# Masked mLSTM keys laid in pairs over both partition halves, and a later order of the side transfers in the first merge part

**Profile.** One profiled execution on the slowest core, in us unless ns is written; L12 is line 12 of the kernel. 1 busy time (PEld: TensorE's weight loads), 2 busy tenths in 40 slices (PEclk: granted clock), 3 DMA queues, 4 the chain that ended last, 5 costly groups with the idle time before them and its releaser, 6 DMA issues.

```text
span 2382.4 us, 29650 instructions
## 1 busy us (share of the span) xinstructions
PE 1822.7 (77%) x10264; PEld 1012.4 (42%) x10264; DVE 1526.2 (64%) x3510; ACT 999.3 (42%) x2544; POOL 665.5 (28%) x608
## 2 busy tenths in 40 slices
PE   7987799888697688888888887677666666666665
PEld 5765786566696455555554343331111111111110
DVE  3138353388454777776788876677766676666754
ACT  3231223211344455656545654445443444343443
POOL 0014000000000343344433344443433443434431
PEclk9989889899798899999999898886766776767766
DMA  5241522232753799999999999999999999999996
GB/s 162 75 124 39 159 62 73 72 100 82 248 169 107 308 415 414 415 416 415 414 408 413 406 410 419 418 419 418 417 422 421 420 407 421 421 417 420 413 416 273
DMA packets 168139, 741.27 MB, mean 311 GB/s; under 512 B 16001, under 2 KB 46789, under 8 KB 94136
## 3 DMA queue, kind: packets, MB, share of 16 engines
q0 software_dynamic: 82944, 604.02, 61.4%
q1 hardware_dynamic: 85048, 135.40, 17.0%
HBM read 719.55 MB, written 16.66 MB: 309 GB/s over the span
## 4 chain that ended last, share of the span: by engine, by line
DMA 39%; PE 14%; ACT 8%; DVE 5%; issue 2%; POOL 0%; ACTq 0%; POOLq 0%; DVEq 0%
DMA lower<-in_experts,upper 38%; PE bank L2364 8%; PE bank L1895 6%; DVE lower L2212 3%; DMA upper<-in_experts,upper 1%; ACT upper L2287 1%; ACT upper L2283 1%; ACT L2280 1%; PE bank L1892 1%; ACT upper L2280 1%; ACT L2266 1%; ACT upper_w_split L1689 0%; DVE upper_w_split L1774 0%; PE bank L2334 0%; DVE upper L2212 0%
## 5 line engine op out<-in xcount | busy, mean ns | idle before, releaser
L2364 PE MATMUL bank<-lower,upper 64*64 64x512 f32 x4016 | 711.5, 794 | 351.3 <-ACT upper L2287 350.1
L2212 DVE SCALAR_TENSOR_TENSOR lower<-lower 128x1024 f32<-128x1024 f32 x502 | 614.3, 1224 | 339.5 <-DMA lower<-in_experts,upper 338.3
L2140 POOL DMA_INDIRECT lower<-in_experts,upper x502 | 548.1, 1092 | 796.7 <-PE bank L2364 767.7
L1895 PEld LDWEIGHTS bank<-upper_x_split,upper_w_split 128*128 128x128 f32 x2688 | 394.2, 203 | 191.1 <-issue 106.5
L1895 PE MATMUL bank<-upper_x_split,upper_w_split 128*128 128x320 f32 (+1 forms) x2688 | 436.9, 319 | 49.9 <-DVE upper_w_split L1774 38.7
L2364 PEld LDWEIGHTS bank<-lower,upper 64*64 64x64 f32 x4016 | 128.4, 159 | 813.4 <-ACT upper L2287 776.1
L2280 ACT ACTIVATE upper<-upper 128x1 f32<-128x1 f32 x576 | 115.7, 201 | 617.4 <-DVE lower L2212 525.9
L2140 POOL DMA_INDIRECT upper<-in_experts,upper x74 | 80.6, 1090 | 717.8 <-DVE upper L2194 577.6
L271 PE MATMUL bank<-upper_w_split,upper_x_split 128*128 128x512 f32 (+1 forms) x912 | 215.7, 399 | 11.4 <-DVE upper_w_split L253 11.4
L2287 ACT ACTIVATE upper<-lower,upper 128x64 f32<-128x64 f32 x576 | 200.4, 348 | 19.1
L2283 ACT ACTIVATE upper<-upper 128x1 f32<-128x1 f32 x576 | 169.7, 295 | 54.6 <-ACT upper L2280 1.8
(11 more groups left out here) (263 smaller groups left out, 1803.8 us busy)
## 6 DMA issues: line engine op xcount, KB each, us to landing
upper<-in_w_in SPq DMA_DIRECT2D x40, 512.0 KB, 3.7
lower<-in_w_pq SPq DMA_DIRECT2D x64, 256.0 KB
lower<-in_w_in SPq DMA_DIRECT2D x64, 256.0 KB
lower<-in_w_in SPq DMA_DIRECT2D x24, 512.0 KB, 3.6
upper<-in_state_C SPq DMA_DIRECT2D x8, 1024.0 KB, 7.7
out_C_s<-upper SPq DMA_DIRECT2D x16, 512.0 KB, 4.1
lower<-in_experts,upper POOLq DMA_INDIRECT x502, 16.0
lower<-in_x_prompt SPq DMA_DIRECT2D x8, 512.0 KB, 7.8
```

What stands on the lines that cost most here:

```text
L1895: ins = pe.matmul(self.bank(g, j)[:, 0:n], w[:, j * P:(j + 1) * P], self.xs[:, xp, k, 0:n], **flags)
L2140: pool.indirect_dma_start(ring[place(n)], None, I["experts"], bass.IndirectOffsetOnAxis(numbers[:, g, k:k + 1], 0)).then_inc(arrived[place ...
L2212: dve.scalar_tensor_tensor(out=u, in0=u, scalar=1.0, in1=xn2[:, tile_of(g), :], op0=ALU.mult, op1=ALU.mult, accum_out=dots[:, g % 2, k:k + ...
L2364: ins = pe.matmul(sums_of(c)[i][j * QUAD:(j + 1) * QUAD, :], diag[half, n % NDIAG, :], ring[place(n)][half, D + j * GRP:D + (j + 1) * GRP] ...
```

**Starting point.**

| what | value |
|---|---|
| median of 3 runs | 2387.74 us |
| lowest and highest of them | 2383.43 and 2388.71 us |
| time of the profiled execution | 2384.23 us |
| its span in the trace | 2382.4 us |
| mean granted TensorE clock | 0.842 |
| busy: TensorE, VectorE, ScalarE, GpSimd | 77%, 64%, 42%, 28% of the span |
| HBM traffic over the span | 309 GB/s |
| mLSTM core in the trace | 447.7 to about 610 us |
| first merge part | 612.1 to about 777 us |

**Computes.**

```python
def mlstm_chunked(q, k, v, i_pre, logf, C0, n0, m0):
    ...
        wk = jnp.exp(b[..., -1:] - b + ii - m_new[..., None])
        dec = jnp.exp(b[..., -1] + m - m_new)
        C_new = dec[..., None, None] * C + jnp.einsum('bhsd,bhsv->bhdv', ki * wk[..., None], vi)
        n_new = dec[..., None] * n + jnp.einsum('bhs,bhsd->bhd', wk, ki)
...
def hybrid_layer(...):
    ...
    merged = jax.nn.sigmoid(gate_r) * br + jax.nn.sigmoid(gate_m) * bm
    x = x + merged @ w_out
    x = x + peer(rmsnorm(x, norm2_g), w_pq, sub_keys1, sub_keys2, expert_u, expert_v)
```

**Change tried.** In `mlstm`, the values of the sample tokens are copied to partitions 64 to 127 as well, and so are the weighed keys. `kz` then holds four pairs of sequences instead of eight single ones: the even sequence of a pair on the lower 64 partitions, the odd one on the upper. The multiply that writes it covers 128 partitions x 1024 elements instead of 64 x 2048. The 16 products take their operands from the lower or the upper half in turn, and the blocks are numbered anew, so that the two sequences of a pair follow each other. In `merge_first`, the loads of the tokens, the norm row and the keys and the two copies of the late tokens' operands are issued behind the weights of groups 2 to 5 instead of all behind those of group 0.

```diff
-    kz = A.take(NB, DH, at=0)
+    kz = A.take(NB // 2, DH, at=0)
...
+    def sample_block(i):
+
+        return 2 * (i // 4) + i % 2, i // 2 % 2
...
             sp.dma_start(n_rows[0:NB * H, :], I["state_n"]).then_inc(S["small"], 16)
+            sp.dma_start(v[NS:P, NCH], v[0:NS, NCH]).then_inc(S["v_twice"], 16)
...
                     dve.tensor_tensor(of(c, kw, kw_s)[0:n, 2 * half:2 * half + 2], bank[4 + half][0:n, :].rearrange("p (h e) -> p h e", h=2),
                                       bc(of(c, wkd, wkd_s)[0:n, 2 * half:2 * half + 2], n, 2, DH), ALU.mult).then_inc(S["kw"], 1)
+                    if sample:
+                        dve.tensor_tensor(kw_s[NS:P, 2 * half:2 * half + 2], bank[4 + half][0:n, :].rearrange("p (h e) -> p h e", h=2),
+                                          bc(wkd_s[0:n, 2 * half:2 * half + 2], n, 2, DH), ALU.mult).then_inc(S["own"], 1)
+                        chain.n += 1
+                        dve.wait_ge(S["own"], chain.n)
...
-                dve.tensor_tensor(kz[0:NS], mid(kw_s[0:NS, h, :], NB, NS, NB, DH), bc(T["batch_rows"][0:NS], NS, NB, DH),
+                dve.tensor_tensor(kz, mid(kw_s[:, h, :], NB // 2, P, NB // 2, DH), bc(T["batch_pairs"], P, NB // 2, DH),
                                   ALU.mult).then_inc(S["kz"], 1)
...
-                for s in range(NB):
-                    for e in range(2):
-                        dve.wait_ge(S["kv_s"], 2 * NB * h + 2 * s + e + 1)
-                        dve.scalar_tensor_tensor(out=Cs[:, h % 2, s, e], in0=Cs[:, h % 2, s, e],
-                                                 scalar=decB[:, s, h:h + 1], in1=kv_bank(2 * s + e),
-                                                 op0=ALU.mult, op1=ALU.add).then_inc(S["Cs_new"], 1)
+                for i in range(2 * NB):
+                    s, e = sample_block(i)
+                    dve.wait_ge(S["kv_s"], 2 * NB * h + i + 1)
+                    dve.scalar_tensor_tensor(out=Cs[:, h % 2, s, e], in0=Cs[:, h % 2, s, e],
+                                             scalar=decB[:, s, h:h + 1], in1=kv_bank(i),
+                                             op0=ALU.mult, op1=ALU.add).then_inc(S["Cs_new"], 1)
...
                 pe.wait_ge(S["kz"], h + 1)
-                for s in range(NB):
-                    for e in range(2):
-                        i = 2 * s + e
-
-                        if i < 4:
-                            pe.wait_ge(S["C_new"], 2 * H * (h + 1) - 3 + i)
-                        else:
-                            pe.wait_ge(S["Cs_new"], 2 * NB * h + i - 3)
-                        pe.matmul(kv_bank(i), kz[0:NS, s, e * P:(e + 1) * P], v[0:NS, NCH, h, :],
-                                  start=True, stop=True).then_inc(S["kv_s"], 1)
+                pe.wait_ge(S["v_twice"], 16)
+                for i in range(2 * NB):
+                    s, e = sample_block(i)
+                    lanes = slice(s % 2 * NS, (s % 2 + 1) * NS)
+                    if i < 4:
+                        pe.wait_ge(S["C_new"], 2 * H * (h + 1) - 3 + i)
+                    else:
+                        pe.wait_ge(S["Cs_new"], 2 * NB * h + i - 3)
+                    pe.matmul(kv_bank(i), kz[lanes, s // 2, e * P:(e + 1) * P], v[lanes, NCH, h, :],
+                              start=True, stop=True).then_inc(S["kv_s"], 1)
...
                 for u in range(merge.U):
                     merge.load(sp, g, u)
-                if g == 0:
+                if g == 2:
+                    sp.dma_start(yr_last, yrT[:, :, FIRST_TOK:]).then_inc(moved, 16)
+                if g == 3:
+                    sp.dma_start(hm_last, hmT[:, :, FIRST_TOK:]).then_inc(moved, 16)
+                if g == 4:
                     for c in FIRST:
                         sp.dma_start(x1[:, c, :], I["x_prompt"][c * P:(c + 1) * P, :]).then_inc(merge.xin, 16)
+                if g == 5:
                     sp.dma_start(g_row, I["norm2_row"].broadcast_to([P, D])).then_inc(merge.row, 16)
-                    sp.dma_start(yr_last, yrT[:, :, FIRST_TOK:]).then_inc(moved, 16)
-                    sp.dma_start(hm_last, hmT[:, :, FIRST_TOK:]).then_inc(moved, 16)
                     sp.dma_start(keys[:, 0], I["keys1"]).then_inc(moved, 16)
                     sp.dma_start(keys[:, 1], I["keys2"]).then_inc(moved, 16)
```

More of the change, by code:

```diff
@@ L1060, in mlstm @@
              "yturned hm qz kz decm dec_done dec_in n_turned n_in n_out n_out_turned n_out_rows n_col ml "
-             "y_s ys_copied kv_s Cs_new").split()
+             "y_s ys_copied kv_s Cs_new v_twice").split()
     S = {x: sem("p4_" + x) for x in names}
```

**After the run.** The edit hardly moved the run time (-0.27%).

| | before | after |
|---|---|---|
| median | 2388.4 us (20 runs) | 2381.55 us (20 runs) |
| lowest and highest | 2383.43 and 2390.66 us | 2379.36 and 2383.61 us |
| time and span of the profiled execution | 2384.23 and 2382.4 us | 2380.97 and 2379.2 us |
| busy: TensorE, VectorE, ScalarE, GpSimd | 77%, 64%, 42%, 28% | 76%, 64%, 42%, 28% |
| mean granted TensorE clock | 0.842 | 0.839 |

The medians differ by 6.85 us. The ratio is 0.9973, with a 95% interval of 0.9967 to 0.998, which holds gains of 4.8 to 7.9 us. The profiled execution of before took 2384.23 us, near the low end of its runs, so the two traces differ by 3.2 us only. What a trace gives is therefore taken stage by stage, not from the spans.

The account below looks back on a forecast made before the run. Two stretches ahead of the transfer-held expert stage each bound the kernel through their engines' chains. Core gain about 1.5 us plus merge gain 1.6 us make 3.1 us (0.13%): 2384.6 us, range 2379 to 2390 us.

Parts of the forecast that it names:

- The multiply's price: mLSTM core, masked keys on VectorE: a 128 x 1024 multiply costs near 1.2 us instead of 2.27 us, 1.05 us less.
- How much of it shows: mLSTM core: of the 1.05 us cut, 0.80 us shows in three rounds and all in the last, 3.4 us gained.
- The two halves bring TensorE nothing: mLSTM core, sample products: taking halves in turn gains TensorE nothing, as VectorE's state additions set that stretch.
- The second copy of the weighed keys: mLSTM core, ahead of the diagonal TensorE awaits: two more 64 x 512 multiplies cost 1.3 us with waits, all counting.
- The copy of the values ahead of the small loads: mLSTM core: the values' copy goes ahead of the small loads, worth perhaps 0.6 us.
- The merge part: First merge part: the second group's weights no longer wait behind 4 MB of side transfers; TensorE's gap closes, 1.6 us gained.
- The strongest way to the other side: First merge part: 1.28 MB copies delay later weights a few us at groups 3 to 6, about 2394 us; slower chance 0.11.
- The expert stage only began earlier: Expert stage: held by its transfers, it should only begin earlier or later by what the two stretches ahead gain or lose.

**Why the prediction was right on the side and low in size.**

The prediction said that both parts would gain, 1.5 us in the core and 1.6 us in the merge part, 3.1 us together, and that the time would stay within 0.2% of before (chance 0.62). Measured were 6.85 us on the first chip and 5.36 us on a second, ratios of 0.9973 and 0.9977. The time, 2381.55 us, lies inside the range of 2379 to 2390 us; the outcome was the less likely one, faster by over 0.2% (0.27).

**The main cause.** With the mLSTM core's part of the change alone the kernel took 2382.62 us against 2386.12 us, so the core gives 3.5 of 5.4 us. The stage became 3.78 us shorter (164.37 to 160.59 us). The largest piece is the masked keys: the four multiplies took 1.22 us each in place of 2.27 us, and since VectorE works through its list in order and TensorE waits for what stands behind them, 1.05 us came off in each of three of the four rounds, 3.2 us. The other pieces are told below: shorter state additions (1.2 us less), a second copy of the weighed keys (1.7 us more) and shifts of TensorE's clock, which gave 2.15 us back in one round and cost 0.7 us in another and 0.3 us at the end. Together they make the 3.78 us. This split is read from the traces; the narrower multiply was not run by itself. The second part, transfers issued later, alone gave 2384.27 us against the same 2386.12 us, 1.85 us, and 1.86 us on top of the core's part. The stages of the traces account for 3.8 and 1.2 us, 5.0 us together; the further 1.5 us that the first chip showed over the second are not traced to any stage.

**The multiply's price: right.** Forecast near 1.2 us from the two multiplies of 64 x 512 elements, 0.64 us each; measured 1.22 us.

**How much of it shows: 3.4 us forecast; 3.2 us in three of the rounds, and a loss of 0.7 us in one.** The core has four rounds, 0 to 3, and in each TensorE waits for VectorE ahead of the spread of the next chunk's diagonal, the matmuls with which the next scores begin. The prediction let the cut of 1.05 us count up to the 0.80 us for which TensorE stood idle behind the sample outputs, in three rounds, and whole in the last. Two things were off. The 0.80 us was read in round 1 and taken for round 0 too, where the idle time was 2.19 us; it became 1.13 us, so the whole cut showed there. It showed whole in round 3 as well (1.68 us idle before, 0.62 us after), as forecast. But in rounds 1 and 2 the prediction took TensorE's own time as fixed. There both engines start from the same VectorE multiply: behind it TensorE needed 6.88 us for its own work, VectorE 7.68 us to what the spread waits for, and the difference is the 0.80 us. With VectorE's path down to 6.62 us, a TensorE path of 6.88 us would have come in last and only 0.8 us would have shown (an estimate from these rows). What moved was TensorE's path: 5.30 us in round 1, so all 1.05 us showed and the idle time grew to 1.32 us, and 8.39 us in round 2, so the spread came 0.73 us later behind that multiply than before and nothing of the cut showed. The granted clock, in the lines below (stretch and length, busy us of TensorE, its weight loads, VectorE, ScalarE and GpSimd with counts, clock, DMA share, GB/s), was 0.75 in both rounds before, and 1.00 and 0.60 after. The lines are TensorE's stretch in rounds 1 and 2, before and then after.

```profile
504.89:511.77 6.88, 6.87 (x42) 4.15 (x42) 6.88 (x10) 1.28 (x4) 0.00 (x0) 0.75 0.82 265
538.97:545.84 6.87, 6.87 (x42) 4.08 (x42) 6.87 (x10) 1.28 (x4) 0.00 (x0) 0.75 0.92 301
```

```profile
504.53:509.83 5.30, 5.29 (x42) 3.27 (x42) 5.30 (x9) 1.28 (x4) 0.00 (x0) 1.00 0.80 268
537.39:545.78 8.39, 8.39 (x43) 4.88 (x43) 6.47 (x10) 1.28 (x4) 0.00 (x0) 0.60 0.75 247
```

**The two halves bring TensorE nothing: wrong, about 1.2 us.** The 16 additions of a round took 6.69, 6.52, 6.52 and 6.91 us before and 6.36 to 6.37 us after, 1.2 us together. The prediction read this stretch as VectorE's alone; in fact TensorE's 32 passes, two for each product, held it back slightly with their 7.20 to 7.25 us. With all even sequences first and then all odd ones, one change of halves in a round, the passes took 7.08 us in one round and 6.74 us in another, and the additions 6.37 and 6.58 us. The Trainium skill, "TensorE: Matmul & The Clock Gate", section "The mechanism", says that the load of weights overlaps a running matmul only when the row groups differ. The direction agrees with the 7.25 us of passes in one half against 7.08 us with one change; a gain of 1.0 of the 1.2 us from a single change is not what that sentence alone would lead one to expect, and the measurement decides.

**The second copy of the weighed keys: mis-sized, 1.3 us forecast, 1.67 us measured.** The prediction priced them by two multiplies in a row, 1.27 us. With a wait behind each, every one of the now four multiplies of 64 x 512 elements starts 0.71 to 0.72 us behind the one before, so the four take 2.86 us where the two took 1.20 us. The spread of chunk 0, for which TensorE waits, moved by 1.67 us.

**The copy of the values ahead of the small loads: 0.6 us forecast, nothing measured.** TensorE's first products began 3.57 us behind the core's start in both kernels (451.31 - 447.74 and 452.82 - 449.25), and the turn of the state n, which waits for the small loads, followed 2.1 us later in both.

**The clock in the core: not in the prediction, and large in single rounds.** A clock of 1.00 is the 2.4 GHz level all through, and less is a share of time at 1.2 GHz. In round 0 the low stretches mostly went: from the core's start to the additions of round 0 the time changed by -1.54 us, and with the 1.66 us of the second copy and the 1.05 us of the multiply taken off, -2.15 us are left. Three TensorE stretches hold it: 16 score products (3.59 to 2.81 us), the spread of chunk 1 (1.35 to 1.10 us) and eight products behind it (3.37 to 2.21 us). The lines of the first and the last, before and then after:

```profile
467.59 3.59 PE L1448 MATMUL bank<-lower 128*128 128x128 f32 x16
...
481.53 3.37 PE L1489 MATMUL bank<-lower,upper 128*128 128x257 f32 x8
```

```profile
470.77 2.81 PE L1458 MATMUL bank<-lower 128*128 128x128 f32 x16
...
482.66 2.21 PE L1499 MATMUL bank<-lower,upper 128*128 128x257 f32 x8
```

From the additions of round 1 to those of round 2 the time changed by +0.60 us (34.07 to 34.67 us); with 1.05 us of the multiply and 0.15 us of the additions taken off, +1.80 us are left: the 1.05 us of the cut that did not show and some 0.7 us more. Behind the last round +0.31 us are left in the same way; eight matmuls there took 1.12 us at a clock of 0.50 in place of 0.71 us at 1.00. The three sum to about zero, which no step of the prediction foresaw: that the core's gain comes so close to that of four full cuts is luck. The shifts go with the new core, as all five traces with it have round 2 at 34.67 to 34.71 us and all three with the old one 34.07 us; why the clock fell where it did stays open. The wider stretches around the three rounds, before and after (columns as above):

```profile
475.74:491.64 15.90, 12.73 (x67) 8.88 (x64) 12.97 (x31) 4.90 (x11) 0.00 (x0) 0.89 0.00 0
504.24:523.74 19.50, 17.01 (x93) 12.60 (x94) 14.80 (x32) 5.35 (x14) 0.00 (x0) 0.91 0.34 108
537.74:557.74 20.00, 16.94 (x93) 12.48 (x94) 15.30 (x31) 5.28 (x14) 0.00 (x0) 0.91 0.33 106
```

```profile
477.25:493.15 15.90, 13.46 (x83) 9.44 (x80) 14.27 (x37) 5.79 (x14) 0.00 (x0) 1.00 0.00 0
505.75:525.25 19.50, 17.14 (x100) 12.69 (x98) 14.74 (x36) 5.51 (x13) 0.00 (x0) 1.00 0.32 106
539.25:559.25 20.00, 18.95 (x98) 13.39 (x98) 13.51 (x33) 4.88 (x10) 0.00 (x0) 0.88 0.23 76
```

The low stretch of round 2 fell on the sample outputs, whose 32 passes took 5.51 us in place of 4.04 us, so TensorE became the last to finish.

```profile
540.34 5.51 PE L1515 MATMUL bank<-upper 128*64 128x257 f32 x32
...
545.78 1.13 PE L1449 MATMUL bank<-upper,lower 128*128 128x512 f32 x2
```

The spread behind it now has no idle time before it. Ahead of this low stretch TensorE had idled 2.68 us for VectorE, as it had before the change, and in round 1 after it, where the clock stayed at 1.00.

**The merge part: the mechanism right, the size about right, 1.6 us forecast.** With the later transfers alone the kernel took 1.85 us less, but the interval of that run just reaches zero. In the traces, the time from the first weights to the output projection is 1.3 us shorter on average (five with the old order, three with the new, with no overlap). ScalarE's wait for the second group's weights vanished and with it TensorE's 1.64 us gap. A single pair of traces hides it (147.14 and 147.42 us), because the clock behind the 3.59 us idle time of the output projection differs: in five traces with the old order the 24 products took 5.7 us twice (clock 1.00) and 8.2 us three times (0.67 to 0.68), in three with the new order 7.2 us each time (0.78 to 0.79). The first trace of before had the short form. The Trainium skill, "TensorE: Matmul & The Clock Gate", section "What's actually happening", says that the number of slow matmuls varies from run to run of one kernel. The old order's 5.7 and 8.2 us for the same 24 products, here in the middle of a kernel, agree; the three equal values of the new order show no scatter, but three are few. Whether the steadier clock belongs to the new order stays open.

**The strongest way to the other side did not happen.** The 1.28 MB copies behind groups 2 and 3 were to hold up later weights and give about 2394 us. In the changed kernel TensorE was busy for 19.29 and 19.27 us in two stretches of 20 us across and behind the copies, against 19.28 us in both before: the four buffers covered them.

**The expert stage only began earlier: right.** The prediction left its length alone. From its first transfer to the end of the span it took 1623.2 us in the trace before and 1621.9 us in the trace after, and 1621.9 us again in a second trace of the kernel before; over all eight traces it is 1621.9 to 1623.7 us.

**What to carry to other kernels.**

Price a cut in one engine's in-order list along both paths from the last place where the two engines start together. The idle time of the waiting engine is the slack between the paths and caps what the cut can show, but only while that engine's own work takes as long as before: here TensorE's went from 6.88 to 5.30 us in one round and to 8.39 us in the next, with its granted clock. Read that idle time in every round (2.19, 0.80, 0.80 and 1.68 us here) and not in one. Put side transfers of several MB behind weights that are already four pieces ahead, not behind the first group of a stage, whose successor has no cushion yet. Before trusting a stage length of one trace, look at matmuls of a fixed count behind a long idle time in a second trace: here they moved a stage of 147 us by about 2 us.

**What the runs showed of the hardware that was not expected.**

- A VectorE multiply costs by elements in a partition, not by partitions: 64 x 2048 took 2.27 us and 128 x 1024 took 1.22 us for the same 131072 results. This was expected; what was not is that 16 products of 64 rows ran shorter when half of them sat on the upper partitions, even with one change of halves (32 passes in 6.74 to 7.09 us, against 7.20 to 7.25 us).
- The clock's low stretches in the core repeat exactly: two traces of before have the same four distances between the additions to 0.01 us, and in the four other traces with the new core round 2 is always 34.67 to 34.71 us long. In the merge part, behind 3.59 us of idle time, the same 24 matmuls took 5.7, 7.2 or 8.2 us, at a clock of 1.00, 0.78 or 0.68.
- With the new core TensorE's clock was another in work that the change leaves as it is: the same 42 matmuls took 6.88 us at a clock of 0.75 in two rounds before, and 5.30 us at 1.00 in one and 8.39 us at 0.60 in the other after.
- Two kernels' medians on two chips differed by 6.85 and by 5.36 us; the kernel before itself had 2388.4 us on one and 2386.12 us on the other.
